# One expert per turn of the expert loop, on a ring of twelve weight units

## The edit

Each engine's loop has 32 turns of one expert. The ring has twelve units, so unit i of an expert always lies in the same place. The index product of TensorE and the indices of VectorE are made for expert e + 2 and its row gather is started in turn e for e + 3 counted from one, with the slot columns kept apart (`sidx_next`, `wcol_next`) and moved on in time. The gate-up product takes FIRST, LAST and, under an if/else, MID in one pass over the weights; each of the first six units is freed as it is used up, and the last two steps are done block by block, so that FIRST ends before LAST. The down product of FIRST stands on its own; that of LAST (and MID) follows and frees the units. The down weights of two rows per partition are read as one stretch (`(p h) n`), and the activation is transposed in even and odd columns to match. In TensorE's program and in SyncE's:

```diff
+            def load(e, i, landed_before, freed):
...
+                    src = w_dn[0, e, d * 2 * P:(d + 1) * 2 * P, :].rearrange("(p h) n -> p (h n)", h=2)
+                back = (i - IN_FLIGHT) % PER_E
+                sp.wait_ge(arrive[back], landed_before + (before[back] + (16 if i >= IN_FLIGHT else 0)))
+                sp.nop().then_inc(settled, 1)
+                sp.wait_ge(wfree, freed)
+                sp.dma_start(unit(i), src).then_inc(arrive[i], 16)
...
-            with pe.Fori(0, NE // WAYS) as it:
-                for u in range(WAYS):
-                    e = it * WAYS + u
...
+            with pe.Fori(0, NE) as e:
...
+                def gate_up(blocks, between):
+
+                    for n, (r, _) in enumerate(blocks):
+                        ins = gate_up_bias(r)
+                        if n == 0:
+                            ins.then_inc(wfree, 1)
+                    for k in range(KD - 2):
+                        arrived(k)
+                        if k in between:
+                            between[k]()
+                        for r, x_of in blocks:
+                            ins = gate_up_step(r, x_of, k)
+                        ins.then_inc(wfree, 1)
+                    arrived(KD - 2)
+                    arrived(KD - 1)
+                    for n, (r, x_of) in enumerate(blocks):
+                        ins = gate_up_step(r, x_of, KD - 2)
+                        if n == len(blocks) - 1:
+                            ins.then_inc(wfree, 1)
+                        gate_up_step(r, x_of, KD - 1).then_inc(gu_done[r], 1)
...
+                ahead = {2: columns_ahead, 4: lambda: index_sums(e + 2, e + 3)}
+                mids = loads(pe, 1, e)
+                m0 = loads(pe, 0, e)
+                pe.wait_ge(xT_lo, e + 1)
+                pe.wait_ge(xT_hi, e + 1)
+                pe.wait_ge(pick_ready, e + 1)
+                with pe.If(mids > 0):
+                    gate_up([x_first, x_last, x_mid], ahead)
+                with pe.Else():
+                    gate_up([x_first, x_last], ahead)
+                turn_act(FIRST, e + 1)
+                with pe.If(mids > 0):
+                    more = loads(pe, 3, e)
+                    with pe.If(more > 0):
...
+                    pe.nop()
+                pe.wait_ge(gidx_ready, e + 3)
+                turn_rows(e + 2)
+                pe.wait_ge(y_ready[FIRST], e + 1)
+                down_bias(FIRST).then_inc(wfree, 1)
+                pe.wait_ge(tr_copied[FIRST], e + 1)
+                for c_ in range(KD):
+                    if c_ % 2 == 0:
+                        arrived(GU_UNITS + c_ // 2)
+                    if c_ == 6:
+                        turn_act(LAST, e + 1)
+                    down_step(FIRST, c_)
+                with pe.If(mids > 0):
+                    turn_act(MID, m0 + mids)
+                    pe.wait_ge(spread_read, e + 2)
+                    down_bias(LAST)
+                    pe.wait_ge(y_ready[MID], m0 + mids)
+                    down_bias(MID).then_inc(bias_used, 1)
+                    pe.wait_ge(tr_copied[LAST], e + 1)
...
+                with pe.Else():
+                    pe.wait_ge(spread_read, e + 2)
+                    down_bias(LAST).then_inc(bias_used, 1)
+                    pe.wait_ge(tr_copied[LAST], e + 1)
+                    for c_ in range(KD):
+                        ins = down_step(LAST, c_)
+                        if c_ % 2 and c_ < KD - 1:
+                            ins.then_inc(wfree, 1)
```

VectorE's loop changes with it (`mids` and `m0` are read from the table at its head, as before):

```diff
+            with dve.Fori(0, NE) as e:
...
+                make_onehot(e + 2, e + 2)
+                gather_indices(e + 2)
+                for r in (FIRST, LAST):
+                    act_a(r, e + 1)
+                    act_b(r, e + 1)
+                move_columns(e)
+                dve.wait_ge(cols_moved, e + 1)
+                slot_columns(e + 2)
...
+                xt_copy(e + 2)
+                scale_y(FIRST, wcol[:, 0:1], e, e + 1)
+                dve.wait_ge(bias_used, e + 1)
+                make_pick(e + 1)
+                scale_y(LAST, wcol[:, 1:2], e, e + 1)
```

More of the change, by code:

```diff
@@ L168, in build @@
     gidx = tiny(1, I32); gidx_x = tiny(1, I32); padrow = tiny(1); jcol = tiny(1)
-    sidx = [tiny(3, I32) for _ in range(2)]; wcol = [tiny(3) for _ in range(2)]
+    sidx_next = tiny(3, I32); wcol_next = tiny(3)
+    sidx = tiny(3, I32); wcol = tiny(3)
     sidx_m = tiny(1, I32); wcol_m = tiny(1)
@@ L329, in _ @@
             sp.wait_ge(biases_made, 2)
-            with sp.Fori(0, NE // WAYS) as it:
-                for u in range(WAYS):
[L333 to L347, removed]
+            def load(e, i, landed_before, freed):
+                if i < GU_UNITS:
+                    src = w_gu[0, e, i * P:(i + 1) * P, :]
+                else:
+                    d = i - GU_UNITS
+                    src = w_dn[0, e, d * 2 * P:(d + 1) * 2 * P, :].rearrange("(p h) n -> p (h n)", h=2)
[4 more added lines that the diff above has]
+                sp.dma_start(unit(i), src).then_inc(arrive[i], 16)
+            for i in range(PER_E):
+                load(0, i, 0, i + 1)
+            sp.wait_ge(tables_ready, 1)
+            with sp.Fori(1, NE) as e:
+                sp.wait_ge(extra_done, loads(sp, 2, e) + 1)
+                sp.nop().then_inc(settled, 1)
+                for i in range(PER_E):
+                    load(e, i, e * 16, e * PER_E + (i + 2))
             sp.wait_ge(moe_done, 1)
@@ L416, in _ @@
             then(pool.iota(padrow, [[0, 1]], base=4 * T, channel_multiplier=4, allow_small_or_imprecise_dtypes=True))
-            then(pool.memset(rank1[:, NE, :], 0.0))
-            then(pool.memset(rows[:, NE, :, :], 0.0))
+            then(pool.memset(rank1[:, NE:NE + 2, :], 0.0))
+            then(pool.memset(rows[:, NE:NE + 2, :, :], 0.0))
             then(pool.memset(rows[:, 0:NE, :, 5:6], 1.0))
@@ L471, in _ @@
             pool.wait_ge(tables_ready, 1)
-            with pool.Fori(0, NE // WAYS) as it:
-                for u in range(WAYS):
-                    e = it * WAYS + u
[L475 to L505, removed]
@@ new lines, in _ @@
+            gather(2, 1)
+            with pool.Fori(0, NE) as e:
+                mids = loads(pool, 1, e)
+                m0 = loads(pool, 0, e)
+                with pool.If(e > 0):
+                    settle(FIRST, e)
+                    settle(LAST, e)
+                with pool.If(loads(pool, 4, e) > 0):
+                    settle(MID, m0)
+                with pool.If(mids > 0):
+                    more = loads(pool, 3, e)
+                    x0 = loads(pool, 2, e)
+                    with pool.If(more > 0):
+                        with pool.Fori(0, more) as i:
+                            add_rows(MID, sidx_m, m0 + i + 1)
+                            settle(MID, m0 + i + 1)
+                            pool.wait_ge(gidx_x_ready, x0 + i + 1)
+                            pool.nop().then_inc(settled, 1)
+                            pool.indirect_dma_start(xgx, None, h2_dram,
+                                                    bass.IndirectOffsetOnAxis(ap=gidx_x[0:BLK, :], axis=0),
+                                                    bounds_check=T - 1, oob_is_err=False
+                                                    ).then_inc(gathered_x, 16)
+                    pool.nop()
+                gather(e + 3, e + 2)
+                pool.wait_ge(cols_moved, e + 1)
+                add_rows(FIRST, sidx[:, 0:1], e + 1)
+                add_rows(LAST, sidx[:, 1:2], e + 1)
+                with pool.If(mids > 0):
+                    add_rows(MID, sidx_m, m0 + mids)
@@ L525, in _ @@
             act.wait_ge(c_turned, 1)
-            act.activation(csig, ps[7][:, 0:8], ACT.Sigmoid).then_inc(c_sig, 1)
+            act.activation(csig, ps[7][:, 0:8], ACT.Sigmoid).then_inc(act_small, 1)
             for i in range(NT):
@@ L541, in _ @@
             act.wait_ge(lamv_half, 2)
-            act.activation(lamv[:, 2:4], lamv[:, 0:2], ACT.Exp).then_inc(lam_exp, 1)
+            act.activation(lamv[:, 2:4], lamv[:, 0:2], ACT.Exp).then_inc(act_small, 1)
             act.wait_ge(g1_done, 1)
@@ L641, in _ @@
             act.wait_ge(top_diff, 1)
-            act.activation(wts, wts, ACT.Exp).then_inc(top_exp, 1)
+            act.activation(wts, wts, ACT.Exp).then_inc(act_small, 1)
             def sigmoid(r, n):
@@ L657, in _ @@
             act.wait_ge(tables_ready, 1)
[L658 to L677, removed]
+            with act.Fori(0, NE) as e:
+                mids = loads(act, 1, e)
+                m0 = loads(act, 0, e)
+                sigmoid(FIRST, e + 1)
+                sigmoid(LAST, e + 1)
+                act_turned(FIRST, e + 1)
+                with act.If(mids > 0):
+                    sigmoid(MID, m0 + 1)
+                    more = loads(act, 3, e)
+                    with act.If(more > 0):
+                        with act.Fori(0, more) as i:
+                            act_turned(MID, m0 + i + 1)
```

(171 more changed lines are left out.)

215 lines of the change are left out of this document (38 added, 177 removed).

## The computation

```python
def expert_block(args):
    tok_b, w_b, e = args
    xb = tokens[tok_b]                       # rows of the tokens of expert e
    gu = xb @ w_gu[e] + b_gu[e]              # 1024 x 2048: 8 MB of weights
    glu = jnp.minimum(gu[:, :D_FF], SWIGLU_LIMIT)
    lin = jnp.clip(gu[:, D_FF:], -SWIGLU_LIMIT, SWIGLU_LIMIT)
    act = glu * jax.nn.sigmoid(SWIGLU_ALPHA * glu) * (lin + 1)
    y = act @ w_dn[e] + b_dn[e]              # 1024 x 1024: 4 MB of weights
    return y * w_b[:, None].astype(y.dtype)
out = jax.ops.segment_sum(y.reshape(n_rows, d), row_tok, num_segments=n_tok)
```

## Baseline

| | |
|---|---|
| median of 3 runs | 1542.97 us (1536.28 to 1547.73) |
| the profiled execution's own time | 1540.41 us |
| its span | 1538.7 us |
| mean granted TensorE clock | 0.924 |
| PE busy | 1292.7 us, 84% |
| DVE busy | 445.4 us, 29% |
| ACT busy | 178.7 us, 12% |
| POOL busy | 211.1 us, 14% |
| HBM read | 463.70 MB; 312 GB/s read and written over the span |

### Profiler output for the unedited kernel

The page is one execution under the profiler, slowest core; times in us unless marked ns, Lnnn a source line. Parts: engine busy times, 40 slices in busy tenths (PEclk is TensorE's granted clock), DMA queues, the critical chain, the costliest instruction groups (busy, mean ns, idle before and its releaser), DMA issues.

```text
span 1538.7 us, 33324 instructions
## 1 busy us (share of the span) xinstructions
PE 1292.7 (84%) x12680; PEld 591.0 (38%) x12681; DVE 445.4 (29%) x1426; ACT 178.7 (12%) x465; POOL 211.1 (14%) x179
## 2 busy tenths in 40 slices
PE   5999988949987997697879987888799889869984
PEld 2356454423433443333333333343344334323432
DVE  3279865451221222022112221211122212211222
ACT  3033233110000000000000000000000000000002
POOL 0000712021111111111111111111011111101111
PEclk9999999969999999799889999999899989979997
DMA  9845127248999799979998999999999999998984
GB/s 329 325 148 181 42 77 313 82 167 311 393 375 363 256 359 383 372 282 389 368 340 322 384 368 348 346 383 395 338 366 374 353 341 392 346 386 334 373 327 134
DMA packets 106844, 479.56 MB, mean 312 GB/s; under 512 B 12768, under 2 KB 25456, under 8 KB 71696
## 3 DMA queue, kind: packets, MB, share of 16 engines
q1 hardware_dynamic: 87104, 449.35, 75.7%
q0 software_dynamic: 15072, 18.75, 6.2%
q10 hardware_dynamic: 4432, 8.09, 1.5%
HBM read 463.70 MB, written 17.04 MB: 312 GB/s over the span
## 4 chain that ended last, share of the span: by engine, by line
PE 77%; issue 12%; DVE 7%; DMA 3%; ACT 1%; SPq 1%; POOL 0%; DVEq 0%; POOLq 0%; ACTq 0%
PE ps L1127 73%; PE ps L1408 2%; DMA reg_h<-h_rows,small 2%; DVE reg_x L850 1%; PE ps L1452 1%; DMA ring<-in_w_ada 1%; PE ps L1249 1%; DVE small L816 1%; DVE ring L818 0%; SPq L300 0%; DVE ring L795 0%; DMA ring<-moe_rows 0%; DVE ring L1120 0%; DVE reg_x L1004 0%; DVE reg_x L1006 0%
## 5 line engine op out<-in xcount | busy, mean ns | idle before, releaser
L1127 PE MATMUL ps<-ring,reg_h 128*32 128x512 f32 (+2 forms) x5312 | 676.5, 603 | 0.0
L1127 PEld LDWEIGHTS ps<-ring,reg_h 128*32 128x32 f32 (+1 forms) x5312 | 208.1, 116 | 377.4 <-issue 369.7
L1127 PE MATMUL ps<-ring,reg_x 128*32 128x256 f32 x5056 | 309.4, 405 | 0.0
L448 POOL DMA_INDIRECT moe_rows<-reg_h,small x79 | 122.5, 1550 | 842.0 <-DVE reg_h L1016 823.6
L1127 PEld LDWEIGHTS ps<-ring,reg_x 128*32 128x32 f32 x5056 | 180.3, 118 | 115.7 <-issue 26.7
L646 ACT ACTIVATE reg_x<-reg_x 128x256 f32<-128x256 f32 x79 | 32.9, 416 | 1000.0 <-DVE reg_x L1003 1000.0
L1127 PE MATMUL ps<-reg_s,reg_q 128*32 128x256 bf16 (+1 forms) x632 | 52.4, 381 | 96.4 <-issue 83.2
L1016 DVE SCALAR_TENSOR_TENSOR reg_h<-ps,small,mod 128x256 f32<-128x256 f32 x79 | 36.7, 484 | 313.1 <-PE ps L1127 313.1
L1127 PE MATMUL ps<-reg_h,ring 128*128 128x512 f32 (+1 forms) x272 | 98.1, 612 | 3.9 <-DVE mod L869 2.8
L1408 PE MATMUL ps<-ident,reg_h 96*128 96x96 f32 x264 | 36.3, 294 | 69.1 <-issue 65.4
L1003 DVE TENSOR_SCALAR reg_x<-ps 128x256 f32<-128x256 f32 x79 | 33.3, 422 | 201.6 <-PE ps L1127 201.6
(11 more groups left out here) (223 smaller groups left out, 780.5 us busy)
## 6 DMA issues: line engine op xcount, KB each, us to landing
ring<-in_w_gu SPq DMA_DIRECT2D x256, 1024.0 KB, 7.8
ring<-in_w_dn SPq DMA_DIRECT2D x128, 1024.0 KB, 9.3
ring<-in_w_ada SPq DMA_DIRECT2D x16, 1024.0 KB, 4.9
ring<-in_w_ada SPq DMA_DIRECT2D x14, 512.0 KB, 12.4
ring<-in_w_in SPq DMA_DIRECT2D x16, 448.0 KB, 10.0
ring<-in_w_out SPq DMA_DIRECT2D x8, 512.0 KB, 7.2
reg_x<-in_x SPq DMA_DIRECT2D x4, 512.0 KB, 8.1
reg_q<-in_x ACTq DMA_DIRECT2D x1, 2048.0 KB, 16.4
```

The lines of the kernel that those rows point to most:

```text
L448: pool.indirect_dma_start(acc_dram, bass.IndirectOffsetOnAxis(ap=ids, axis=0), ysb[r], None, bounds_check=(T + NPAD) * 4 - 1, compute_op=A ...
L1127: return pe.matmul(o, l, r, start=start, stop=stop, **kw)
```

## Measured

| | before | after |
|---|---|---|
| median | 1539.62 us (1530.85 to 1547.73, 4 runs) | 1435.95 us (1435.39 to 1436.42, 4 runs) |
| span of the profiled execution | 1538.7 us | 1433.7 us |
| mean granted TensorE clock | 0.924 | 0.967 |
| PE busy | 1292.7 us | 1263.2 us |
| instruction packets (q8) | 175, 2.87 MB | 16, 0.26 MB |

A forecast was written before the change was run, and what follows sets the result against it. The prediction took TensorE to set the pace, at 38 us an expert against 31 us for the transfers. It summed 1543 + 180 + 30 + 60 - 40 = 1773 us, range 1650 to 1860 us.

The forecast's parts named there:

- 24 more ways back to the head of the loop at about 8 us, 180 us in all: TensorE's loop head: 31 returns instead of 7, each about 8 us idle less 0.5, adding 180 us.
- the new body is still long, so I expect no cheap way back: TensorE's new loop body: assumed still long, so each return to the head keeps its idle time of about 8 us.
- The first four gate-up steps take 5.02 us instead of 3.77 us at a head, 30 us in all: TensorE's gate-up steps behind a loop head: 1.25 us slower at each of 24 more heads, adding 30 us.
- Two new if/else pairs, 60 us in all: TensorE's new if/else pairs: skipping blocks adds some 2 us an expert, 60 us.
- The waits for the activation stay as they are, 0 us: Activation waits: first block's comes sooner, last block's hides behind the first block's down product; taken as even.
- A steadier stream, 40 us gained: Weight transfers: contiguous down weights (at most 2 us an expert) and units freed one by one, about 40 us saved.
- The way to the other side, a shorter body that makes the way back cheap, about 1447 us: TensorE's loop: if returns are cheap, steadier weights save 3 us an expert, about 1447 us; chance of faster 0.12.

## Review

### Why the prediction was wrong

The main cause of the measured gain is the length of TensorE's loop. The old body of four experts has 4859 instructions in the compiled program and was loaded again at each of its seven jumps back (175 instruction packets of 16 KB in the execution); the new body of one expert has 1663, stays on the engine, and 16 packets are left. With 256 never-executed instructions added to the new loop (1919) the packets are 296 and the time 2006.8 us instead of 1435.95 us. The old order with one expert a turn in every engine's loop (1220 instructions in TensorE's) took 1471.1 us with 14 packets.

- **24 more ways back to the head of the loop at about 8 us, 180 us in all: this is the step that failed.** The 7.1 to 10.5 us of idle time at a head were real, but they were the price of loading code, not of a jump by itself. The new loop's heads cost 0.8 to 1.2 us, so 31 of them cost less than the 7 old ones. The step behind it, "the new body is still long, so I expect no cheap way back", was said without counting its instructions, and no row showed where long begins.
- **The first four gate-up steps take 5.02 us instead of 3.77 us at a head, 30 us in all:** this fell with it. The granted clock was 0.72 in those 5.02 us, behind 8.38 us of idle time, and 1.00 in the 3.77 us. Without such idle time they take 3.61 us, and the mean granted clock of the execution rose from 0.924 to 0.967.
- **Two new if/else pairs, 60 us in all:** the size was wrong. With the loop on the engine the row transposes start with no idle time. With a loop that is loaded, jumps cost up to 7 us inside a turn, and the new order, which has more of them, took 1782 us with four experts a turn, where the old order took 1540 us on its larger ring. That these 1782 us are near my 1773 us is chance: my sum was for one expert a turn, and that case, with a loop just too long, takes 2007 us.
- **The waits for the activation stay as they are, 0 us:** in a short loop the new order is a little better than that. The old order in a short loop waits 23.6 us for VectorE ahead of the activation transposes in 900 us; TensorE's matmuls have no such wait in the kernel after.
- **A steadier stream, 40 us gained, from contiguous down weights that cost up to 0.5 us less a unit and from units freed one by one:** the layout was the wrong cause. With the old layout put back alone the kernel took 1439.6 us, and down units landed in 7.4 us instead of 9.3 us all the same. The old order and layout with one expert a turn had them land in 7.6 us. Why they landed later in the kernel before wasn't tested by itself.
- **The way to the other side, a shorter body that makes the way back cheap, about 1447 us:** this case came true, with the way back cheap indeed, and a faster kernel had a chance of 0.12. That its time lies within 1% of the measured one is partly luck: it put the 96 us down to a steadier stream of weights, 3 us an expert, while short loops under the old order already gave 67 us. What was missing was to ask what the idle time at the head is made of. The profile of the kernel before already had the row: 175 instruction packets.

How the 104 us divide, by ratios to the kernel before: the old order with one expert a turn (1220 instructions in TensorE's loop) on the smaller ring and with the old down layout has 0.9564, 67 us; the new order on the same ring and layout, with unit-by-unit freeing and indices further ahead, has 0.9357, 32 us more; the new down layout 0.9328, 4 us or nothing. The 67 us hold the loss to the smaller ring, which wasn't run with the loop of four, so the length of the loops alone is worth at least that if the smaller ring is no help. They also hold the shorter loops of the other engines: for the old order TensorE's was not shortened by itself, as it was lengthened by itself in the new order. Which part of the new order gives the 32 us was not separated; the activation waits that TensorE's matmuls no longer show and the units that come free sooner (SyncE's waits for them fall from 55.5 to 20.8 us in like stretches) both point to it.

The Trainium skill, page "Runtime: NRT & Kernel Launch", section "Instruction fetch mechanics", says that a taken branch to code outside the engine's current window makes it fetch that code by DMA before it goes on. The traces agree: idle "issue" time of 6 to 10 us at heads, together with instruction packets, and neither in the kernels whose TensorE loop has 1663 or 1220 instructions. The same section gives TensorE 128 KiB, 2048 instructions, for that store. The runs fit it but for one: loops of 1220 and 1663 instructions stayed and those of 2433 and more were loaded again, but a loop of 1919, a little under the figure, was loaded again too. Counted from the start of the compiled program it lies across nine packets of 256 instructions, and 9 packets were measured for each jump back; the loop of 1663 lies across eight, which make 2048. So the store may keep whole packets, but no run tests that by itself.

### What to carry to other kernels

Count the instructions of each engine's loop body in the compiled program, never-entered blocks too, where a float32 matmul is two matmuls and two weight loads, and look at the instruction packets in the profile: if they grow with the turns, the loop is being reloaded, and every jump in it is dear. Here TensorE's loop stayed at 1663 instructions and didn't at 1919. A loop over that bound is worth shortening to below it before anything is done to its schedule; a loop just over it was the worst place to be here (2007 us with one expert a turn, 1796 and 1782 us with two and four), since each short turn pays for a whole reload.

### What the runs showed of the hardware

- The bound for TensorE's loop lies between 1663 and 1919 instructions of the compiled program, and crossing it is a cliff: 571 us for 256 instructions that are never executed. This wasn't narrowed further.
- Each float32 matmul of the source that isn't a transpose ran as two matmuls and two weight loads: a block's 32 matmuls of the down product are 64 records of each kind.
- Unrolling doesn't amortise a reload smoothly: the new order took 1796 us with two experts a turn and 1782 us with four, as jumps inside a long turn wait for code as well (6.80 us behind an if/else).
- ScalarE loads its activation table once a loop turn, whatever the turn holds: 8 loads with four experts a turn, 16 with two, 32 with one, 1283 ns each. The rows of the kernels before and after:

```profile
L646 ACT ACT_TABLE_LOAD x8 | 10.3, 1283 | 11.0 <-issue 11.0
```

```profile
L643 ACT ACT_TABLE_LOAD x32 | 41.1, 1283 | 45.5 <-issue 45.5
```

In the turn looked at it ran at 770.43 us, ahead of the next activation, and between 486 and 1374 us none of TensorE's waits in the kernel after is put down to ScalarE. So these 41.1 us don't appear among what TensorE waits for.
